# SSD scan: dependency lists pruned, next chunk no longer started early, two products moved to GpSimd

**Trace summary.** One profiled execution on the slowest core, in us unless ns is written; L12 is line 12 of the kernel. 1 busy time (PEld: TensorE's weight loads), 2 busy tenths in 40 slices (PEclk: granted clock), 3 DMA queues, 4 the chain that ended last, 5 costly groups with the idle time before them and its releaser, 6 DMA issues.

```text
span 14409.7 us, 193163 instructions; the slowest of 8 cores (14260.8 to 14409.7 us)
## 1 busy us (share of the span) xinstructions
PE 9519.5 (66%) x44416; PEld 4659.6 (32%) x44416; DVE 8045.2 (56%) x10185; ACT 6400.9 (44%) x11259; POOL 1623.6 (11%) x1132
## 2 busy tenths in 40 slices
PE   0675687777776777444468757877777857844447
PEld 0332232323323434333333212333222334333333
DVE  0585455555553653666546835556555346266765
ACT  0412477776652344222232136667777244522221
POOL 0001100000000002333200020000000000133331
PEclk9777789899997887666677778888999978966668
DMA  7203100000026332222360030000000543322225
GB/s 117 92 32 75 45 7 7 7 7 10 6 69 185 87 97 102 65 63 68 88 198 30 25 102 14 7 9 8 7 5 4 153 135 85 131 70 61 67 68 160
DMA packets 691355, 925.36 MB, mean 64 GB/s; under 512 B 525632, under 2 KB 550336, under 8 KB 654016
## 3 DMA queue, kind: packets, MB, share of 16 engines
q1 hardware_dynamic: 604608, 533.33, 12.6%
q0 software_dynamic: 85632, 379.68, 9.4%
HBM read 634.06 MB, written 362.87 MB: 69 GB/s over the span
## 4 chain that ended last, share of the span: by engine, by line
PE 41%; DVE 23%; ACT 15%; issue 12%; DMA 5%; POOL 2%; DVEq 1%; ACTq 1%; SPq 0%; POOLq 0%
PE psb L372 9%; PE psb L719 6%; DVE arena L781 4%; DVE arena L1023 3%; PE psb L838 3%; ACT arena L624 3%; ACT arena L658 3%; ACT arena L613 3%; DVE arena L434 3%; PE psb L443 3%; PE psb L642 3%; PE psb L980 3%; PE psb L664 2%; PE psb L609 2%; PE psb L646 2%
## 5 line engine op out<-in xcount | busy, mean ns | idle before, releaser
L372 PE MATMUL psb<-hT,wch 128*128 128x512 bf16 x9216 | 2293.7, 410 | 507.0 <-ACT arena L528 185.7
L628 DVE TENSOR_TENSOR arena<-arena 128x512 f32<-128x512 f32 (+3 forms) x2176 | 1403.8, 645 | 827.8 <-ACT arena L624 736.9
L372 PEld LDWEIGHTS psb<-hT,wch 128*128 128x128 bf16 x9216 | 937.2, 103 | 1775.2 <-issue 1172.9
L642 PE MATMUL psb<-arena,cmb 128*128 128x512 bf16 (+3 forms) x2304 | 912.8, 396 | 826.3 <-ACT arena L624 643.5
L613 ACT ACTIVATE arena<-psb 128x512 f32<-128x512 f32 (+3 forms) x2304 | 1281.0, 556 | 357.0 <-PE psb L609 354.1
L624 ACT ACTIVATE arena<-arena 128x512 bf16<-128x512 f32 x1792 | 1130.4, 631 | 239.9 <-ACT arena L613 9.6
L632 DVE CAST arena<-arena 128x512 bf16<-128x512 f32 x2176 | 929.2, 427 | 375.6 <-PE psb L664 216.0
L980 PE MATMUL psb<-cm,arena 128*128 128x128 f32 x4096 | 839.5, 390 | 385.9 <-POOL arena L973 385.9
L664 PE MATMUL psb<-arena 128*128 128x512 bf16 (+3 forms) x2304 | 893.3, 388 | 303.0 <-DVE arena L654 290.9
L658 ACT ACTIVATE arena<-psb 128x512 bf16<-128x512 f32 x1792 | 1040.7, 581 | 7.2 <-PE psb L646 5.6
L719 PE MATMUL psb<-arena 128*128 128x512 bf16 x4096 | 924.8, 390 | 111.9 <-issue 73.9
(11 more groups left out here) (150 smaller groups left out, 13943.6 us busy)
## 6 DMA issues: line engine op xcount, KB each, us to landing
arena<-x SPq DMA_DIRECT2D x192, 512.0 KB, 4.9
arena<-h_s SPq DMA_DIRECT2D x192, 512.0 KB, 4.7
arena<-y_s SPq DMA_DIRECT2D x128, 512.0 KB, 5.1
xt_s<-arena POOLq DMA_DIRECT2D x32, 2048.0 KB, 11.2
z_s<-arena POOLq DMA_DIRECT2D x64, 1024.0 KB, 4.2
arena<-xt_s SPq DMA_DIRECT2D x64, 1024.0 KB, 5.0
arena<-z_s SPq DMA_DIRECT2D x64, 1024.0 KB, 4.9
conv_s<-arena POOLq DMA_DIRECT2D x16, 2048.0 KB, 8.3
```

What stands on the lines that cost most here:

```text
L372: S.op("pe", lambda e, k=k: e.matmul(ps[:, :], lhsT=wbuf[:, k, :], rhs=hT[:, k, sb * 512:(sb + 1) * 512], start=(k == 0), stop=(k == 7)), ...
L628: S.op("dve", lambda e, sb_=sb_, c0=c0, W=W: e.tensor_tensor(out=Sf[:, c0:512], in0=Sf[:, c0:512], in1=sb_[:, 0:W], op=ALU.add), reads=[sb ...
L642: S.op("pe", lambda e, ap_=ap_, sb_=sb_, W=W, first=first: e.matmul(ap_[:, 0:W], lhsT=negU_b, rhs=sb_[:, 0:W], start=False, stop=first), r ...
```

**Starting point.**

| what | value |
| --- | --- |
| time, median of 6 runs | 14339.17 us (14273.96 to 14513.72) |
| the profiled execution's own time | 14411.25 us |
| its span, slowest core (5) | 14409.7 us |
| busy share of the span: PE, DVE, ACT, POOL | 66%, 56%, 44%, 11% |
| in a stretch of the scan (12750 to 14050 us): PE, DVE, ACT, POOL busy | 595.0, 899.5, 363.1, 466.7 of 1300 us |
| TensorE's mean granted clock in that stretch | 0.62 of full speed |
| L1023 (state product, VectorE) x256 | 528.5 us, mean 2064 ns, median 683 ns |
| L897 (gate product, VectorE) x64 | 147.8 us, mean 2310 ns |
| L896 (skip sum, GpSimd) x64 | 290.2 us, mean 4535 ns |

**Reference program.**

```python
def step(state, inp):
    xck, ack, bck, cck = inp
    cs = jnp.cumsum(ack, axis=-1)
    seg = cs[..., :, None] - cs[..., None, :]
    decay = jnp.exp(jnp.where(causal, seg, -jnp.inf))
    cb = jnp.einsum('blgn,bsgn->bgls', cck, bck)
    y = jnp.einsum('bgls,bgrls,bsgrp->blgrp', cb, decay, xck)
    y = y + jnp.einsum('blgn,bgrpn,bgrl->blgrp', cck, state, jnp.exp(cs))
    tail = jnp.exp(cs[..., -1:] - cs)
    new_state = (state * jnp.exp(cs[..., -1])[..., None, None]
                 + jnp.einsum('bsgn,bgrs,bsgrp->bgrpn', bck, tail, xck))
    return new_state, y
...
y = y + d_skip.astype(jnp.float32)[:, None] * xs
y = y.reshape(bsz, S, D_INNER) * jax.nn.silu(z.astype(jnp.float32))
yg = y.reshape(bsz, S, SSM_GROUPS, D_INNER // SSM_GROUPS)
yg = yg * lax.rsqrt(jnp.mean(yg * yg, axis=-1, keepdims=True) + EPS)
```

**Change tried.** In the scheduler an operation now depends, of each engine, only on the latest operation (transfers are all kept), and TensorE signals no longer for an operation that only TensorE waits for. In the scan the next chunk is no longer begun within the current one: loads, x*dt, the C.B product and stage A of group 0 stand at the head of their own chunk, and their results have one buffer each in place of two. The load of z now stands behind that of x. The state's decay product (L1023) and the gate product (L897) go from VectorE to GpSimd.

```diff
@@ -19,7 +19,7 @@
 
 
 class _Op:
-    __slots__ = ("eng", "fn", "deps", "sig", "sigval", "isdma", "dma_i")
+    __slots__ = ("eng", "fn", "deps", "sig", "sigval", "isdma", "dma_i", "idx")
 
 
 class Sched:
@@ -49,6 +49,7 @@
     def _add(self, eng, fn, reads, writes, pwrites, isdma):
         op = _Op()
         op.eng, op.fn, op.isdma, op.sig, op.sigval, op.dma_i = eng, fn, isdma, False, 0, -1
+        op.idx = len(self.ops[eng])
         deps = {}
         for k in reads:
             r = self.res.get(k)
@@ -68,9 +69,16 @@
             deps[id(w)] = w
         self.pend[eng] = []
         deps.pop(id(op), None)
-        op.deps = list(deps.values())
+        best = {}
+        keep = []
+        for d in deps.values():
+            if d.isdma:
+                keep.append(d)
+            elif d.eng not in best or d.idx > best[d.eng].idx:
+                best[d.eng] = d
+        op.deps = keep + list(best.values())
         for d in op.deps:
-            if not d.isdma:
+            if (not d.isdma) and not (d.eng == eng == "pe"):
                 d.sig = True
         for k in reads:
             r = self.res.setdefault(k, {"w": [], "rc": {}, "rd": []})
@@ -869,15 +877,15 @@
         tmpys = [cv.f32(512) for _ in range(2)]
         sqs = cv.bf16(2048)
         ybf = cv.bf16(2048)
-        xss = [cv.bf16(2048) for _ in range(2)]
+        xs = cv.bf16(2048)
         xst = cv.bf16(2048)
         dxs = cv.f32(2048)
         btl = [cv.bf16(512) for _ in range(2)]
         bctl = [cv.bf16(1024) for _ in range(2)]
         dtll = [cv.f32(64) for _ in range(2)]
-        ecss = [cv.f32(32) for _ in range(2)]
-        etots = [cv.f32(32) for _ in range(2)]
-        cbms = [cv.bf16(512) for _ in range(2)]
+        ecs = cv.f32(32)
+        etot = cv.f32(32)
+        cbm = cv.bf16(512)
         ULb = [cv.f32(1024) for _ in range(2)]
         Eb = [cv.bf16(1024) for _ in range(2)]
         MTb = [cv.bf16(1024) for _ in range(2)]
@@ -894,7 +902,7 @@
             if piece == 0:
                 zt, ztk = P["zt"], P["ztk"]
                 S.op("pool", lambda e, ytok=ytok: e.tensor_tensor(out=ytok, in0=ytok, in1=dxs, op=ALU.add), reads=["dxs"], writes=[ytk])
-                S.op("dve", lambda e, ytok=ytok, zt=zt: e.tensor_tensor(out=ytok, in0=ytok, in1=zt, op=ALU.mult), reads=[ztk], writes=[ytk])
+                S.op("pool", lambda e, ytok=ytok, zt=zt: e.tensor_tensor(out=ytok, in0=ytok, in1=zt, op=ALU.mult), reads=[ztk], writes=[ytk])
                 S.op("act", lambda e, ytok=ytok: e.activation(out=sqs, in_=ytok, func=AF.Square), reads=[ytk], writes=["sqs"])
             elif piece == 1:
                 S.op("dve", lambda e, gst=gst: e.tensor_reduce(out=gst[:, 0:4], in_=sqs.rearrange("p (g d) -> p g d", g=4), axis=AX.X, op=ALU.add),
...
-        def chunk_pre(c):
...
+        pending = None
+        for c in range(32):
             tsl = slice(c * 128, (c + 1) * 128)
-            p = c % 2
+            ytok = ytoks[c % 2]
+            ytk = ("ytok", c % 2)
...
             S.dma("sp", xt, xt_s[tsl, :], reads=["xt_s"], writes=[xtk])
+            if c >= 1:
+                zt, ztk = zrot.next()
+                S.dma("sp", zt, z_s[(c - 1) * 128:c * 128, :], reads=["z_s"], writes=[ztk])
...
-            X["A0"] = stageA(X, 0)
-            return X
...
-            S.op("dve", lambda e: e.tensor_tensor(
-                out=state[:, gs].rearrange("p (h d) -> p h d", h=8), in0=state[:, gs].rearrange("p (h d) -> p h d", h=8),
-                in1=etot[:, hsl].unsqueeze(2).broadcast_to([128, 8, 64]), op=ALU.mult),
-                reads=[etk], writes=[("state", g)])
...
+                S.op("pool", lambda e, gs=gs, hsl=hsl: e.tensor_tensor(
+                    out=state[:, gs].rearrange("p (h d) -> p h d", h=8), in0=state[:, gs].rearrange("p (h d) -> p h d", h=8),
+                    in1=etot[:, hsl].unsqueeze(2).broadcast_to([128, 8, 64]), op=ALU.mult),
+                    reads=["etot"], writes=[("state", g)])
...
-        Xn = chunk_pre(0)
-        for c in range(32):
-            X = Xn
...
-            nxt = X["A0"]
...
+            nxt = stageA(0)
             for g in range(4):
                 cur = nxt
                 if g < 3:
-                    nxt = stageA(X, g + 1)
...
-                if g == 3 and c + 1 < 32:
-                    Xn = chunk_pre(c + 1)
-                stageB(X, g, *cur)
+                stageB(g, *cur)
                 if pending is not None:
                     tail_piece(pending, g)
-            pending = {"c": c, "ytok": X["ytok"], "ytk": X["ytk"], "gst": gsts[c % 2], "gk": ("gst", c % 2)}
+            pending = {"c": c, "ytok": ytok, "ytk": ytk, "gst": gsts[c % 2], "gk": ("gst", c % 2)}
```

More of the change, by code:

```diff
@@ L927, in tail_piece @@
                       reads=[ytk_], pwrites=[("y_s", cc_) for cc_ in range(16)])
-        def chunk_pre(c):
-            X = {"c": c, "p": c % 2}
+        pending = None
+        for c in range(32):
             tsl = slice(c * 128, (c + 1) * 128)
-            p = c % 2
+            ytok = ytoks[c % 2]
+            ytk = ("ytok", c % 2)
             xt, xtk = xrot.next()
@@ L937, in chunk_pre @@
             bct3 = bct.rearrange("p (g t) -> p g t", g=8)
[L938 to L943, removed]
             S.dma("sp", xt, xt_s[tsl, :], reads=["xt_s"], writes=[xtk])
+            if c >= 1:
+                zt, ztk = zrot.next()
+                S.dma("sp", zt, z_s[(c - 1) * 128:c * 128, :], reads=["z_s"], writes=[ztk])
+                pending["zt"], pending["ztk"] = zt, ztk
             S.dma("sp", bt, bt_s[tsl, :], reads=["bt_s"], writes=[btk])
@@ L947, in chunk_pre @@
             S.dma("sp", dl, dtl_s[tsl, :], reads=["dtl_s"], writes=[dlk])
-            S.op("dve", lambda e: e.tensor_tensor(
+            S.op("dve", lambda e, xt=xt, dl=dl: e.tensor_tensor(
                 out=xs.rearrange("p (h d) -> p h d", h=32), in0=xt.rearrange("p (h d) -> p h d", h=32),
                 in1=dl[:, 0:32].unsqueeze(2).broadcast_to([128, 32, 64]), op=ALU.mult),
-                reads=[xtk, dlk], writes=[xsk])
-            S.op("pe", lambda e: e.matmul(psb[5][:, 0:32], lhsT=ones_f, rhs=dl[:, 32:64], start=True, stop=True),
+                reads=[xtk, dlk], writes=["xs"])
+            S.op("pe", lambda e, dl=dl: e.matmul(psb[5][:, 0:32], lhsT=ones_f, rhs=dl[:, 32:64], start=True, stop=True),
                  reads=[dlk, "cm"], writes=[("pb", 5)])
-            S.op("pe", lambda e: e.matmul(psb[5][:, 32:64], lhsT=tri_f, rhs=dl[:, 32:64], start=True, stop=True),
+            S.op("pe", lambda e, dl=dl: e.matmul(psb[5][:, 32:64], lhsT=tri_f, rhs=dl[:, 32:64], start=True, stop=True),
                  reads=[dlk, "cm"], pwrites=[("pb", 5)])
-            S.op("act", lambda e: e.activation(out=etot, in_=psb[5][:, 0:32], func=AF.Exp), reads=[("pb", 5)], writes=[etk])
-            S.op("act", lambda e: e.activation(out=ecs, in_=psb[5][:, 32:64], func=AF.Exp), reads=[("pb", 5)], writes=[ecsk])
+            S.op("act", lambda e: e.activation(out=etot, in_=psb[5][:, 0:32], func=AF.Exp), reads=[("pb", 5)], writes=["etot"])
+            S.op("act", lambda e: e.activation(out=ecs, in_=psb[5][:, 32:64], func=AF.Exp), reads=[("pb", 5)], writes=["ecs"])
             for g in range(4):
-                S.op("pe", lambda e, g=g: e.matmul(psb[7][:, g * 128:(g + 1) * 128], lhsT=bct3[:, g, :], rhs=bct3[:, 4 + g, :],
-                                                   start=True, stop=True),
+                S.op("pe", lambda e, g=g, bct3=bct3: e.matmul(psb[7][:, g * 128:(g + 1) * 128], lhsT=bct3[:, g, :], rhs=bct3[:, 4 + g, :],
+                                                              start=True, stop=True),
                      reads=[bctk], writes=[("pb", 7)] if g == 0 else (), pwrites=() if g == 0 else [("pb", 7)])
@@ L964, in chunk_pre @@
                 in1=tri_f.unsqueeze(1).broadcast_to([128, 4, 128]), op=ALU.mult),
-                reads=[("pb", 7), "cm"], writes=[cbk])
-            X["A0"] = stageA(X, 0)
-            return X
[L969 to L1023, removed]
-                out=state[:, gs].rearrange("p (h d) -> p h d", h=8), in0=state[:, gs].rearrange("p (h d) -> p h d", h=8),
-                in1=etot[:, hsl].unsqueeze(2).broadcast_to([128, 8, 64]), op=ALU.mult),
-                reads=[etk], writes=[("state", g)])
[L1027 to L1030, removed]
@@ L1032, in l1_ssd, with stageA @@
-        pending = None
-        Xn = chunk_pre(0)
-        for c in range(32):
-            X = Xn
[L1036 to L1039, removed]
-            nxt = X["A0"]
+                reads=[("pb", 7), "cm"], writes=["cbm"])
+            def stageA(g):
+                hsl = slice(g * 8, (g + 1) * 8)
+                ul, ulk = ulrot.next()
+                ul3 = ul.rearrange("p (h s) -> p h s", h=8)
+                S.op("pool", lambda e, ul3=ul3, dl=dl, g=g: e.tensor_tensor(
+                    out=ul3, in0=ustrict.unsqueeze(1).broadcast_to([128, 8, 128]),
```

(58 more changed lines are left out.)

**Outcome.** The edit saved 1.6% of the run time.

The kernel after took 14141.08 us (median of 10 runs, 14035.75 to 14259.53) against 14374.27 us for the kernel before (median of 20 runs, 14219.83 to 14513.72). Counting only executions in which neither half of the chip ran slower than the other, the ratio is 0.9841, 95% interval 0.9778 to 0.9904, so 1.0 to 2.2% faster. The prediction had said 14,490 us and slower.

The account below looks back on a forecast made before the run. It saw no engine full in the scan: each of 64 chunks (48.4 us) is a chain through four engines. +5.4, +2.9, -2.9 and -2.2 make +3.2 us a chunk, +205 us; fewer waits may return some 50: 14,490 us, range 14,080 to 14,660.

Parts of the forecast that it names:

- What the prediction held against the moves: Scan: GpSimd would be occupied 19.4 to 20.7 us nearly without a gap, making VectorE wait, +5.4 us a chunk.
- the special cost: Scan: a VectorE operation on two SBUF inputs stands still while GpSimd works; the decay product took 6.10 us, mean 2.06.
- The sum for the later part of the chunk: Scan, later in the chunk: -2.9 and -2.2 us for products VectorE no longer has, +2.9 for the skip sum's later start.
- -2.9 for the x*dt and mask products: Scan, later in the chunk: VectorE no longer has these products there (2.3 and about 0.6 us), -2.9 us a chunk.
- -2.2 for the decay products of the other groups: Scan: VectorE no longer has the three remaining state decay products, 4 x 2.06 - 6.10, so -2.2 us a chunk.
- +2.9 for a later start of the skip sum: Scan: the skip sum starts later by one more decay-factor product and a state product on GpSimd, +2.9 us a chunk.
- The step that failed: +5.4 us: Scan, group 1: VectorE's mask-and-decay product, before at 15.3 us after the skip sum, waits for GpSimd's run to end: +5.4 us.
- The opposite case: Scan: VectorE gets in between any two GpSimd operations; a chunk falls to about 43 us, the kernel to about 14,000 us.
- The prediction's other side: Scan, way to a faster kernel: the added 5.4 us wait and most of the decay product's 6.10 us stall vanish.
- a plus (later start) and a minus (products out of the chain): Scan, early start ended: skip sum later, +2.9 us a chunk; x*dt and mask products gone from later in the chunk, -2.9.
- Booked at some 50 us: Outside the scan: fewer waits to issue may give back some 50 us.

**Why the prediction was wrong.**

**Main cause of the measured gain.** The state's decay product and the gate product left VectorE, whose chain of operations paces the scan, for GpSimd, which had the time: 5.0 us of VectorE's own work a chunk (four decay products of 0.68 us, one gate product of 2.31). With both taken back to VectorE the scan takes 1604.8 us per sequence against 1467.4, longer than the 1552.5 of the kernel before; that is 4.3 us a chunk. Taken back singly, each costs about what it lasts: the decay product 2.8 us a chunk (1556.9 us, own duration 3.1), the gate product 2.1 (1534.8 us, own duration 2.33). How much the moves are worth depends on the rest: with the early start of the next chunk kept they gain 1.8 us a chunk (1543.9 to 1485.5 us), since there 4.5 us of VectorE's own work go and 3.2 us of idle time come in their place.

Where the time of a chunk goes on VectorE is shown by its rows, core 5, mean of 58 chunks between two starts of the skip sum. "Stands still" is what the mask-and-decay product, the product of x and the decay factors, and the decay, gate and x*dt products last beyond their undisturbed 0.68 or 2.28 us; idle is time in which no row of VectorE runs.

| kernel | chunk | own work | stands still | idle |
| --- | --- | --- | --- | --- |
| before | 47.2 | 26.8 | 5.9 | 14.4 |
| before, lists pruned | 46.9 | 26.8 | 5.8 | 14.3 |
| the same, both products on GpSimd | 45.1 | 22.2 | 5.3 | 17.6 |
| after, both products back on VectorE | 48.9 | 27.0 | 8.7 | 13.2 |
| after | 44.4 | 21.8 | 10.8 | 11.9 |

What the prediction held against the moves, the longer occupation of GpSimd during which VectorE stands still, cost 2.1 us a chunk (10.8 against 8.7 with both products back), less than half of the work that left.

**Where it was right.** It had the place (the scan) and the special cost right: a VectorE operation on two SBUF inputs stood still while GpSimd worked and ended about 0.55 us after a GpSimd product, in the kernel before (6.10 us for the decay product) and in the kernel after (4.98 us for the product of x and the decay factors), while those with one input in PSUM (0.68 us beside a GpSimd product) did not. This is what the Trainium skill, SBUF — State Buffer, section "Who interferes with whom", states: the second input comes through a read interface shared with GpSimd, as an exclusive lock. The trace agrees. The page says that the first to issue has the lock for its instruction; it does not say who is next when both queue, and on that the forecast hung. The sum for the later part of the chunk was of the right sign too: -2.9 for the x*dt and mask products, which VectorE no longer does there, -2.2 for the decay products of the other groups (its own rows give 4 x 2.06 - 6.10 = 2.1), +2.9 for a later start of the skip sum. These give -2.2 us a chunk; from the end of group 1's mask-and-decay product to the next skip sum 31.2 us became 28.6, so -2.6. The three terms were not measured singly.

**The step that failed: +5.4 us, because VectorE's mask-and-decay product of group 1 "would wait for" the end of GpSimd's whole run, 20.7 us after the start of the skip sum.** It was concluded from one place, where the state's decay product was passed over at two boundaries in a row. Measured after: the product of group 1 starts 11.9 us after the skip sum and ends 15.9 us after it (12713.33 - 12697.47), and before it ended 15.95 us after it too (13005.47 - 12989.52); as means over 58 chunks the ends are 15.85 and 15.96 us. The term is 0, not +5.4, and with it the sign turned; without it the forecast is -2.2 x 64 = -141 us, some 14,150 to 14,200 us, close to the 14,141 measured. That the 14,141 lies within the stated range of 14,080 to 14,660 is owed to the width of the range and not to the mechanism. The opposite case had been named in the prediction (VectorE gets in between GpSimd's operations, about 14,000 us) and was the nearer one.

**What lets VectorE in.** Where GpSimd's next operation has to wait for the result of its own last one, VectorE is served at the boundary. In the kernel after, the gate product on GpSimd needs the skip sum, and VectorE's mask-and-decay product (128x1024 bf16, 0.68 us when nothing holds it) gets in between the two and takes 3.06 us. With the gate product back on VectorE, GpSimd's products follow without a gap and the same product took 8.49 us. With such waits put between all three kinds of GpSimd product in the kernel before, the mean of the decay product on VectorE fell from 2.06 to 0.92 us. That waits between GpSimd's products end the passing-over is shown; whether the wait itself does it or the 0.14 us that it leaves between two products is not. Nor is the full rule: with no such wait in between, VectorE was passed over at some boundaries (two in a row with the gate product back on it, the second of them ahead of the skip product; three in a row, 9.33 us, with both products back on it) and served at others (in the kernel after, ahead of the decay-factor product and ahead of the state's decay product). What decides there stays open.

**The stall was not the price either.** The prediction's other side priced most of the 6.10 us stall of the state's decay product on VectorE as time to be won. It is not: with it nearly gone (the kernel before with waits between GpSimd's products) the scan went only from 1552.5 to 1534.9 us, as the gate product (2.31 to 4.77 us) and the next group's product (0.73 to 1.12) took the wait over.

**The early start.** Its loss was booked as a plus (later start) and a minus (products out of the chain) that cancel. By itself it costs 61 us per sequence (1543.9 to 1604.8 us, both products on VectorE), and with both products on GpSimd it gains 18 (1485.5 to 1467.4). That the sign turns with the moves is shown. The table has how: without the early start VectorE idles less and stands still more, by -1.1 and +2.9 us a chunk with both products on it, by -5.7 and +5.5 with both on GpSimd. What goes is the wait for TensorE's matmuls ahead of the first VectorE operation on their result (10.3 to 2.3 us a chunk with both products on VectorE, 13.9 to 1.2 with both on GpSimd); what comes is a wait of about 7 us at the head of the chunk for ScalarE's exponentials. So the moved products lengthened the wait that dropping the early start removes; that it is this and nothing else was not tested.

**The pruned lists.** Booked at some 50 us, they gave about 31 us in the normalise-and-transpose stage, four times 173.6 to 165.9 us with the pruning alone, and some 6 to 9 us per sequence in the scan. That is roughly the size, and about two thirds of it come from a stage that the prediction did not name. Of the 233 us between the medians, some 201 are placed (170 scan, 31 this stage); the rest is smaller than the width of the ratio's interval.

**What to carry to other kernels.**

When an operation stands still for a resource that another engine holds, its excess duration is not what its removal gains: ask who takes the wait over, and count the work that the pacing engine does itself. Moving 5.0 us of such work a chunk to an engine with idle time gained 4.3 us here in one order of the operations and 1.8 in the other, even though in the first it made the contention worse. Before forecasting starvation from one row, look whether the operation is passed over at every boundary, and whether the holder's operations depend on one another.

**What the runs showed of the hardware.**

VectorE, waiting for what GpSimd holds, is not served at every boundary of two GpSimd products: the state's decay product before was passed over at two boundaries (6.10 us), the mask-and-decay product at two with the gate product back on VectorE (8.49 us) and at three with both back (9.33 us), and in the kernel after at none (3.06 us), where the next GpSimd product waited for the one ahead. GpSimd loses in turn: a product that comes second to a short VectorE product takes 0.25 to 0.45 us more (decay factors 2.34 for 1.88, gate 4.77 for 4.51), and behind VectorE's gate product, in the kernel before with added waits, the decay factors took 3.76 us for 1.90. And with the lists pruned alone 30,841 semaphore instructions fell away (of 193,163 instructions of core 5), and the matmuls that signal went from 42,240 to 11,546 of 44,416; that was worth only some 45 us of 14,374 (31 in the normalise-and-transpose stage, the rest in the scan).
